# Probability-weighted values of a neighbourhood attention: which operand of TensorE is loaded and which streams

**Trace summary.** How to read it: one execution, slowest core, us unless ns; L and a number is a source line. 1 busy time by engine, 2 the same in 40 slices (tenths; PEclk the granted TensorE clock), 3 DMA queues, 4 the chain that set the end, 5 groups by cost and what they waited for, 6 DMA issues and landing times.

```text
span 2098.9 us, 36993 instructions; the slowest of 8 cores (2083.0 to 2098.9 us)
## 1 busy us (share of the span) xinstructions
PE 1932.2 (92%) x13308; PEld 970.2 (46%) x13308; DVE 982.8 (47%) x1509; ACT 1105.1 (53%) x1612; POOL 315.4 (15%) x423
## 2 busy tenths in 40 slices
PE   1698999999999888999998999999999897899999
PEld 0244665444444354444443466644444344544444
DVE  0676556632233376633247755574313345664311
ACT  1578997532036676532037799953202676753200
POOL 1353111000014300000014411100000440000000
PEclk8799999999999877999999999999999996699999
DMA  8687655285356762286354675536633667224451
GB/s 151 150 153 167 112 104 97 41 147 110 70 90 133 169 207 81 41 144 110 72 93 107 167 155 102 102 61 110 126 71 76 131 157 212 105 41 81 82 110 50
DMA packets 62474, 235.40 MB, mean 112 GB/s; under 512 B 18144, under 2 KB 18272, under 8 KB 39776
## 3 DMA queue, kind: packets, MB, share of 16 engines
q0 software_dynamic: 34160, 155.29, 43.0%
q1 hardware_dynamic: 28144, 77.75, 10.6%
HBM read 350.55 MB, written 37.75 MB: 185 GB/s over the span
## 4 chain that ended last, share of the span: by engine, by line
PE 71%; ACT 10%; DMA 8%; DVE 5%; issue 5%; POOL 1%; DVEq 0%; ACTq 0%; SPq 0%; POOLq 0%
PE ps L917 21%; PE ps L903 21%; ACT work L1002 7%; PE ps L707 7%; PE ps L891 5%; PE ps L770 4%; PE ps L714 3%; PE ps L857 3%; DMA nk<-work 2%; DMA xT_sb<-xT 2%; PE ps L752 2%; DMA slab<-w_qk 1%; DMA nv<-vst 1%; PE ps L676 1%; PE ps L725 1%
## 5 line engine op out<-in xcount | busy, mean ns | idle before, releaser
L903 PE MATMUL ps<-hT,slab 128*128 128x512 bf16 x2048 | 446.5, 379 | 2.8 <-ACT hT L961 2.8
L917 PE MATMUL ps<-work,slab 128*128 128x512 bf16 x2048 | 443.2, 379 | 0.0
L1002 ACT ACTIVATE work<-ps 128x1024 bf16<-128x1024 f32 x320 | 304.7, 1024 | 26.7 <-PE ps L752 25.4
L917 PEld LDWEIGHTS ps<-work,slab 128*128 128x128 bf16 x2048 | 200.4, 98 | 241.6
L903 PEld LDWEIGHTS ps<-hT,slab 128*128 128x128 bf16 x2048 | 199.4, 98 | 242.6 <-issue 4.6
L707 PE MATMUL ps<-hT,slab 128*128 128x512 bf16 x1024 | 253.4, 389 | 26.6 <-ACT hT L961 19.2
L770 PE MATMUL ps<-work 128*128 128x129 bf16 x2560 | 205.7, 223 | 2.4 <-issue 1.5
L1236 DVE SCALAR_TENSOR_TENSOR xT_sb<-ps,modT,xT_sb 128x512 f32<-128x512 f32 x64 | 48.1, 751 | 304.0 <-PE ps L917 304.0
L770 PEld LDWEIGHTS ps<-work 128*128 128x128 bf16 x2560 | 149.1, 98 | 75.5 <-issue 68.4
L950 ACT ACTIVATE sqs<-xT_sb 128x512 bf16<-128x512 f32 x70 | 44.1, 629 | 256.7 <-DVE xT_sb L1236 225.9
L707 PEld LDWEIGHTS ps<-hT,slab 128*128 128x128 bf16 x1024 | 101.4, 99 | 156.6 <-issue 43.5
(11 more groups left out here) (132 smaller groups left out, 2195.0 us busy)
## 6 DMA issues: line engine op xcount, KB each, us to landing
slab<-w_fc POOLq DMA_DIRECT2D x64, 1024.0 KB, 8.6
slab<-w_ada POOLq DMA_DIRECT2D x48, 1024.0 KB, 9.2
slab<-w_qk POOLq DMA_DIRECT2D x16, 1024.0 KB, 10.9
nk<-work SPq DMA_DIRECT2D x64, 256.0 KB, 2.9
nv<-vst SPq DMA_DIRECT2D x64, 256.0 KB, 2.9
tabs<-bias SPq DMA_DIRECT2D x16, 1024.0 KB, 7.9
hT<-bias SPq DMA_DIRECT2D x16, 1024.0 KB, 6.1
slab<-w_v POOLq DMA_DIRECT2D x8, 1024.0 KB, 8.8
```

The lines of the kernel that those rows point to most:

```text
L903: ins = e.matmul(bank(n % 4), slab(it)[:, kc * 512 + (f % 4) * 128:kc * 512 + (f % 4) * 128 + 128], h3[:, kc, half(hf)], start=kc == 0, st ...
L917: ins = e.matmul(bank(g % 4), slab(it)[:, kc * 128:(kc + 1) * 128], h1T[:, kc, half(hf)], start=kc == 0, stop=kc == 31)
L1002: e.activation(out=PT[n % 160 % 6], in_=ps[:, 1024 * (n % 2):1024 * (n % 2) + 1024], func=AF.Exp, scale=0.125)._wait_ge(sd_mm, n + 1).then ...
```

**Old kernel.**

| what | value |
|---|---|
| time, median of 3 runs (lowest, highest) | 2098.37 us (2096.23, 2251.3) |
| the profiled execution: its own time, and its span | 2100.39 us, 2098.9 us |
| TensorE busy | 1932.2 us (92%), 13308 matmuls |
| VectorE busy | 982.8 us (47%) |
| ScalarE busy | 1105.1 us (53%) |
| GpSimd busy | 315.4 us (15%) |
| neighbourhood attention of layer 1 (731.6 to 834.6 us) | PE 85.52, DVE 71.33, ACT 76.93 us busy of 103.00; mean granted clock 0.72 |
| its last third (1809.8 to 1844.2 us) of layer 3 | PE 30.36, DVE 20.74, ACT 22.87 us busy of 34.40; mean granted clock 0.53 |
| chain that ended last | PE 71%, ACT 10%, DMA 8%, DVE 5%, issue 5% |

**Computes.**

```python
s_win = jnp.einsum('brjqhd,brjkhd->bhrjqk', qg, kg).astype(jnp.float32) * scale + bias[None]
s_win = jnp.where(mask[None, None, None], s_win, NEG_INF)
s_ctx = jnp.einsum('brjqhd,bkhd->bhrjqk', qg, kc).astype(jnp.float32) * scale
p = jax.nn.softmax(jnp.concatenate([s_win, s_ctx], axis=-1), axis=-1)
o = (jnp.einsum('bhrjqk,brjkhd->brjqhd', p[..., :nw].astype(v.dtype), vg)
     + jnp.einsum('bhrjqk,bkhd->brjqhd', p[..., nw:].astype(v.dtype), vc))
return o.reshape(B, T, H * Dh)
```

**Change tried.** In "nv" the values are now the loaded operand (128 keys x 64 features) and the probabilities stream, up to 512 queries at a time. The two heads of a pair write the two halves of the partitions of PSUM bank 6. The sums come from a second set of matmuls with 64 columns of ones (or of the core's flag) as the loaded operand, written to bank 7, each sum in 64 equal rows. The result has features on the partitions, so "nt" and its copies are gone, and with them their turn in the score ring. ScalarE takes Ln of bank 7 and Exp of its negative ("nl"); VectorE multiplies bank 6 by that straight into qO ("ne"). The next unit's sums wait for the Ln, its values for the multiplication. The tables of values lose their 65th column.

```diff
@@ -119,28 +119,27 @@
 def na_order(l):
-    stream = []
-    for u in range(16):
-        stream += [("ns", l, u, k) for k in (0, 2, 1, 3)]
-        if u > 0:
-            stream.append(("nt", l, u - 1))
-        stream.append(("ns", l, u, 4))
+    stream = [("ns", l, u, k) for u in range(16) for k in (0, 2, 1, 3, 4)]
     out = stream[:3]
     held = []
     for n, it in enumerate(stream):
+        u, k = it[2:]
         if n + 3 < len(stream):
+            if n % 5 == 3:
+                out.append(("nl", l, u))
             out.append(stream[n + 3])
-        if it[0] == "ns":
-            if it[3] == 0 and it[2] > 0:
-                held.append(("nv",) + it[1:])
-                continue
-            out += held + [("nv",) + it[1:]]
-            held = []
-            if it[3] == 4:
-                out.append(("ne", l, it[2]))
-                if it[2] + 4 < 16:
-                    out.append(("bt", l, it[2] + 4))
-    return [("bt", l, 2), ("bt", l, 3)] + out, [[("nt", l, 15)]]
+        if u > 0 and k == 0:
+            held.append(("nv",) + it[1:])
+            continue
+        out += held + [("nv",) + it[1:]]
+        held = []
+        if k == 4:
+            if u == 15:
+                out.append(("nl", l, u))
+            out.append(("ne", l, u))
+            if u + 4 < 16:
+                out.append(("bt", l, u + 4))
+    return [("bt", l, 2), ("bt", l, 3)] + out, []
 def o_order(l, late):
@@ -256,12 +255,13 @@
+
 NA_PARTS = {
-    2: [(0, 0, 128, "g0", True), (1, 128, 128, "g0", True), (2, 256, 128, "g3", True), (3, 384, 128, "g3", True)],
-    3: [(0, 0, 64, "ex", False), (1, 64, 64, "ex", False),
-        (0, 128, 128, "g1", True), (1, 256, 128, "g1", True), (2, 384, 128, "g1", False)],
-    4: [(2, 384, 64, "ex", False), (3, 448, 64, "ex", False),
-        (1, 0, 128, "g2", False), (2, 128, 128, "g2", True), (3, 256, 128, "g2", True)],
+    0: [(0, 0, 512, "c", False)],
+    1: [(0, 0, 512, "c", False)],
+    2: [(0, 0, 256, "g0", True), (256, 256, 256, "g3", True)],
+    3: [(0, 0, 128, "ex", True), (0, 128, 256, "g1", True), (256, 384, 128, "g1", False)],
+    4: [(256, 384, 128, "ex", True), (128, 0, 128, "g2", False), (256, 128, 256, "g2", True)],
 }
...
@@ -372,8 +372,8 @@
         h1T = work[:, 0:32 * NT].rearrange("p (c t) -> p c t", c=32)
         V1d = work[:, 0:8320].rearrange("p (t h e) -> p t h e", t=8, h=8)
         Vsd = work[:, 8320:18720].rearrange("p (t h e) -> p t h e", t=10, h=8)
-        V1n = work[:, 0:8448].rearrange("p (t h e) -> p t h e", t=8, h=16)
-        Vsn = work[:, 8448:16896].rearrange("p (t h e) -> p t h e", t=8, h=16)
+        V1n = work[:, 128:8320].rearrange("p (t h e) -> p t h e", t=8, h=16)
+        Vsn = work[:, 8320:16512].rearrange("p (t h e) -> p t h e", t=8, h=16)
         kX = work[:, 16896:18944].rearrange("p (h c n) -> p h c n", h=2, c=8)
         kT = work[:, 18944:27136].rearrange("p (c t) -> p c t", c=8)
         PT = [work[:, 27136 + i * 1024:27136 + (i + 1) * 1024] for i in range(6)]
...
@@ -571,13 +571,8 @@
                         for b in range(2):
                             e.dma_start(out=Vsn[:, b, :, 0:64], in_=cv_d[l, b].rearrange("p (h e) -> p h e", h=16)) \
                                 .then_inc(att_ld, 16)
-                        e.memset(V1n[:, :, :, 64:65], 1.0)
-                        e.memset(Vsn[:, 2:4, :, 64:65], 1.0)
-                        e.tensor_copy(out=Vsn[:, 0:2, :, 64:65],
-                                      in_=flagb[:, 0:32].rearrange("p (t h e) -> p t h e", t=2, h=16))
-                        e.tensor_copy(out=Vsn[:, 4:8, :, 64:65],
-                                      in_=flagb[:, 0:64].rearrange("p (t h e) -> p t h e", t=4, h=16)) \
-                            .then_inc(ones_ok, 1)
+                        e.memset(work[:, 0:64], 1.0)
+                        e.tensor_copy(out=work[:, 64:128], in_=flagb[:, 0:64]).then_inc(ones_ok, 1)
                     else:
                         for b in range(2):
                             e.dma_start(out=Vsd[:, 8 + b, :, 0:128], in_=cv_d[l, b].rearrange("p (h e) -> p h e", h=8)) \
@@ -799,12 +794,10 @@
                         e.wait_ge(k_bf, max(kth[l, 1, c, 0], kth[l, 1, c, 1]) + 1)
                     if R >= 3:
                         old = na_slot[l, R - 3]
-                        if old[0] == "ns" and old[3] < 2:
+                        if old[3] < 2:
                             e.wait_ge(ex_n, nth[old] + 1)
-                        elif old[0] == "ns":
+                        else:
                             e.wait_ge(add_n, 48 * (l // 2) + 3 * old[2] + old[3] - 1)
-                        else:
-                            e.wait_ge(ot_n, nth[old] + 1)
                     ex0 = 64 if h == 0 else 0
                     for p in range(2):
                         rows = slice(64 * p, 64 * p + 64)
@@ -839,48 +832,39 @@
                         e.wait_ge(v_bf, 16 * l + 8 + n % 80 // 5)
                         e.wait_ge(v_ex, 16 * (l // 2) + 8 + n % 80 // 5)
                     e.wait_ge(ex_n, n + 1)
-                    for p in range(2):
+                    for sums in (True, False):
                         if k == 0 and U >= 1:
-                            e.wait_ge(en_on, U)
-                        parts = [(qb, 128 * qb, 128, "c", False) for qb in range(4)] if k < 2 else NA_PARTS[k]
-                        for qb, col, w, blk, every in parts:
-                            if blk == "c":
-                                V = Vsn[:, k, 2 * c + p, 0:65]
-                            elif blk == "ex":
-                                V = Vsn[:, 2 + h, 2 * c + p, 0:65]
-                            elif every:
-                                V = V1n[:, 4 * h + int(blk[1]), 2 * c + p, 0:65]
-                            else:
-                                V = Vsn[:, 3 + 2 * h + int(blk[1]), 2 * c + p, 0:65]
-                            orow = slice(0, 128) if w == 128 else (slice(64, 128) if h == 0 else slice(0, 64))
-                            o0 = (6 + p) * 512 + qb * 66
-                            ins = e.matmul(ps[orow, o0:o0 + 65], PT[n % 80 % 6][:, p * 512 + col:p * 512 + col + w], V,
-                                           start=k == 0 and qb == 0, stop=k == 4 or (k == 3 and qb == 0 and w == 128),
-                                           skip_group_check=True)
+                            e.wait_ge(en_ln if sums else ot_n, U)
+                        for out0, col, w, blk, every in NA_PARTS[k]:
+                            for p in range(2):
+                                head = 2 * c + p
+                                if blk == "c":
+                                    V = Vsn[:, k, head]
+                                elif blk == "ex":
+                                    V = Vsn[:, 2 + h, head]
+                                elif every:
+                                    V = V1n[:, 4 * h + int(blk[1]), head]
+                                else:
+                                    V = Vsn[:, 3 + 2 * h + int(blk[1]), head]
+                                if sums:
+                                    V = work[:, 0:64] if every else work[:, 64:128]
+                                rows = slice(64 * p, 64 * p + 64)
+                                dst = ps[rows, 3072 + 512 * sums:3584 + 512 * sums]
+                                src = PT[n % 80 % 6][:, p * 512 + col:p * 512 + col + w]
+                                if blk == "ex":
+                                    ex0 = 64 if h == 0 else 0
+                                    dst = dst[:, out0:out0 + 256].rearrange("p (b n) -> p b n", b=2)[:, :, ex0:ex0 + 64]
+                                    src = src.rearrange("p (b n) -> p b n", b=2)
+                                else:
+                                    dst = dst[:, out0:out0 + w]
+                                ins = e.matmul(dst, V, src, start=k == 0, stop=k == 4, skip_group_check=True)
                     ins.then_inc(av_n, 1)
-                elif kind == "nt":
-                    l, u = it[1:]
-                    U = 16 * (l // 2) + u
-                    R = stream_na[it]
-                    if R >= 3:
-                        old = na_slot[l, R - 3]
-                        if old[3] < 2:
-                            e.wait_ge(ex_n, nth[old] + 1)
-                        else:
-                            e.wait_ge(add_n, 48 * (l // 2) + 3 * old[2] + old[3] - 1)
-                    e.wait_ge(en_on, U + 1)
-                    for qb in range(4):
-                        o0 = 2 * (R % 3) * 512 + qb * 128
-                        ins = e.matmul(ps[:, o0:o0 + 128], twb[U % 2][:, qb * 128:(qb + 1) * 128], identb[:],
-                                       start=True, stop=True)
-                    ins.then_inc(en_tr, 1)
                 elif kind == "o":
                     l, m, hf = it[1:]
                     if n % 16 < 4:
                         if is_na(l):
```

(38 more changed lines are left out.)

**After the run.** New time over old: 0.9894, so faster.

| | before | after |
|---|---|---|
| time, median (lowest, highest) | 2098.37 us (2096.23, 2251.3) | 2075.6 us (2074.22, 2146.49) |
| after / before, 95% interval | | 0.9894 [0.9866, 0.9923] |
| the profiled execution: its own time, and its span | 2100.39, 2098.9 us | 2074.79, 2073.2 us |
| one attention: first score product to first MLP product, mean of 8 cores x 2 layers | 144.9 us | 135.7 us |

The change saves 1.1%, some 22 us. Of that, 2 x 9.2 = 18.4 us of the average core lie in the two neighbourhood attentions with the output projections behind them.

What follows compares the result with a forecast made beforehand. No engine full: a loop through TensorE, VectorE and ScalarE bounds each attention unit. About 6.75 us a unit against 6.7 adds 32 x 0.05 = 1.6 us, so 2100 us, no change, between 2079 and 2124.

Steps and rivals of the forecast that it cites:

- the length of the new unit at full clock: Neighbourhood attentions: the new loop of exponentials, multiplication, bias additions, last products, Ln and 0.3 for signals sums to 6.6 us.
- the old unit's 6.7 us: Neighbourhood attentions, kernel before: (831.9 - 731.6) / 15 = 6.7 us a unit, a loop through TensorE, VectorE and ScalarE.
- The two heads' products run side by side: TensorE, value products: 5,120 column times remain if side by side, about 2.2 us beside 2.7 before, little gained.
- The rival by which they would not: Products not side by side, loads of 64 columns exposed: unit 8.1 us, 2143 us in all; slower by over 2% had 0.06.
- A Ln of 0.60 and an Exp of 0.63 us a unit are added to ScalarE: ScalarE, each unit: 1.23 us comes in place of half a copy, beside five exponentials of about 1.05.
- mostly fills idle time: ScalarE in the two attentions: its load rises by Ln and Exp, 1.23 us a unit, but mostly into idle time.
- A mix leaning to the full clock: Attention units: between 6.6 us at full clock and about 7.5 at half, about 6.75 a unit, 1.6 us more over 32.
- TensorE's wait of 0.81 us for VectorE: Attention units: the turn of the result goes, 0.38 us of TensorE and 0.81 us waiting for VectorE.
- Nothing outside the two stages changes: Rest of the kernel: the change acts only in the two neighbourhood attentions, 32 units in all.

**Why the prediction was wrong: the clock.**

The forecast was no change, 2100 us, between 2079 and 2124; measured were 2075.6 us, a ratio of 0.9894 [0.9866, 0.9923]. In the sum, the step that failed is the length of the new unit at full clock, put at 6.6 us and measured at 6.15. In the mechanism, it is that the old unit's 6.7 us was taken for the length of one loop, where it mixes two clocks, and that such a mix was carried over to the new kernel, which runs at full clock past its first units.

**The main cause of the gain is TensorE's granted clock inside the two neighbourhood attentions.** It rose from a mean of 0.73 to 0.98. At full clock an old unit (two heads, half of the tokens) takes 6.04 us and a new one 6.15; the old one took 7.41 near half clock, and 67 of 240 old units ran there. With the clock went the mean unit, from 6.68 to 6.25 us, 15 x 0.43 = 6.4 us a layer. The stretch behind it, to the first MLP product, fell from 30.5 to 27.8 us on average (to 29.0 in the one layer of one core in which the old kernel was at full clock there, so not all of it is the clock). On core 5 the output projection's products in that stretch of layer 1 took up to 634 ns in the old kernel and up to 379 in the new one.

Runs showed the link in both directions. With columns added to the old kernel whose results nobody reads, the clock stood at 0.96 and the kernel took 0.9941 [0.9917, 0.9965] of its time. With the products of the softmax sums left out of the new kernel in four of five steps, the clock fell to 0.82 and it took 0.994 [0.9918, 0.9963] of the old time in place of 0.9894, though it had less to do. So some 10 of the 22 us hang on the columns of the sums. The other 12 or so remained with fewer streamed column times a unit (5632) than in the old kernel (5932): the clock was still higher than there, 0.82 against 0.73, and a unit near half clock shorter, 6.60 us against 7.41. No run says what of this the missing turn of the result brought and what the new order of the operands.

The Trainium skill (TensorE: Matmul & The Clock Gate, Part 1) says that the gate passes half or all of the clock's pulses according to how busy the engine has lately been; the traces agree in the two levels, 7.4 and 6.0 us a unit being their marks in the old kernel.

Point by point:

- *The two heads' products run side by side, so TensorE's own time changes little.* Right: a pair of 512 columns took 0.41 us, where two in a row would take some 0.60. The rival by which they would not, with 2143 us, did not come.
- *A Ln of 0.60 and an Exp of 0.63 us a unit are added to ScalarE.* Right to the hundredth. That ScalarE's load "mostly fills idle time" was wrong: ScalarE is now without a stop, and with both cut to 64 of 512 columns a unit fell from 6.15 to 5.40 us. They are part of the loop that sets the new unit.
- *The new loop takes 6.6 us at full clock.* This is the term of the sum that was mis-sized: it measured 6.15, and 32 x 0.45 = 14.4 us is the larger part of the 24.4 us between forecast and result; with 6.15 the same sum gives some 2086 us. The chain was the right one (Exp, multiplication, two bias additions, an exponential, a context exponential, Ln), but its terms were lengths of instructions plus 0.3 for signals. From start to start the trace has 0.66, 0.61, 1.13, 1.24, 0.97, 0.90 and 0.63 us, 6.14 in all: ScalarE and VectorE start an instruction 0.08 to 0.11 us before the one ahead of it on the same engine has ended, and a hand-over between the two took 0.03. The Trainium skill (ScalarE: Activation LUTs, What ACT_TABLE_LOAD costs) gives an overlap of about 93 ns for back-to-back activations; here one of 1.04 us is followed after 0.95, which agrees.
- *The old unit takes 6.7 us.* As an average this was right (6.68), and the sum does not fail by it; as the length of a loop it hid the cause. The old kernel's clock rows (0.75, 0.59, 0.99 in neighbouring stretches of 20 us) show a mixture of 6.0 at full clock and 7.4 near half clock. Compared with the unsplit mixture, a new unit of 6.6 at full clock looked like no change.
- *A mix leaning to the full clock gives about 6.75 us.* Here the mechanism failed, though it cost the sum little: the mix was to add 0.15 us to the full-clock unit, the mean unit is 0.10 longer than it, and past the first units of a layer the new kernel is at full clock everywhere. The prediction asked what the clock does to the products, not what the products do to the clock.
- *What goes: TensorE's wait of 0.81 us for VectorE ahead of the turn of the result (the product with the identity matrix).* It was named and then given no price. With the turn merely moved one step later, all else of the old kernel kept, a unit took 5.60 us at full clock and the kernel 0.985 [0.9821, 0.9879] of its time; each of its times (2063.3 to 2071.1 us) lies below those of the whole change. The change takes this wait away too, but its loop holds Ln and Exp, and its TensorE waits for VectorE in a new place, 0.87 us before the values of a unit's first step.
- *Nothing outside the two stages changes.* Not quite: the stretch from the last unit to the first MLP product, which the sum over 32 units leaves out, fell by 2.7 us in each of the two layers.

What stays open: how much of the higher clock with the later turn comes from the missing stop and how much from the shorter unit, and what of the change's own gain the missing turn brought; no run separated them.

**What to carry to other kernels.**

Before a loop's period is taken as a base, split it by the granted clock: a period that mixes two clocks hides both the loop's true length and the gain of keeping the clock. In a loop that other engines bound, a kernel that makes TensorE stream more can be the faster one, and one that saves it work the slower. When such a loop is summed, take the terms from start to start in the trace, and not the lengths of the instructions with something added. And price each in-order wait by itself: here an edit that only moves a product one step later gained more than the rewrite that removed the product.

**What the runs showed of the hardware.**

Adding 1920 streamed columns a unit to TensorE raised its mean granted clock from 0.73 to 0.96 in the attentions of a kernel with TensorE busy for 92% of its span, and made the kernel 12 us faster; leaving products out of another lowered the clock from 0.98 to 0.82 and made it some 10 us slower. A higher clock did not need fewer waits: in the 15 units of layer 1 on core 5, TensorE waited 22 us in all for other engines in the old kernel at a clock of 0.72, and 27 us in the new one at 0.97. Two products with 128 rows and 64 columns of weights each, bound for different halves of the partitions of one PSUM bank, ran side by side: 0.41 us for two of 512 columns, against some 0.60 for two full-array products in a row.
